# Sums of weight blocks run one row ahead, a third place for their higher parts, and earlier requests at the end of the pairs, in a one-layer fp32 kernel

## The chip, the cores and the metric

The kernel runs on one core of one Trainium2 chip. The metric is the device time of one execution in microseconds (us), the median of several; lower is better. TensorE multiplies matrices, VectorE and ScalarE work on elements, GpSimd (POOL) and SyncE (SP) ask for transfers here, each through a queue of its own, and 16 DMA engines carry the transfers out.

## The reference

One layer of a backbone for 512 latent and 128 context tokens (640 columns), model width 2048, all in float32. A combined projection makes the input of a gated convolution, queries, keys, values and two gates:

```python
h = rmsnorm(x, n1g) * (1 + sc1) + sh1
u = h @ w_in
glu_in, q, k, v, ga, gb = jnp.split(u, SPLITS, axis=-1)
conv_out = conformer_conv(glu_in, ...)      # a * sigmoid(gate), width 31, LayerNorm, silu, projection
att = latent_attention(rope_2d(q), rope_2d(k), v, ctx_k, ctx_v, sink)   # context_attention for context
mixed = (jax.nn.sigmoid(ga) * conv_out + jax.nn.sigmoid(gb) * (att @ w_attn_out)) @ w_out
x = x + g1 * mixed
x = x + g2 * expert_choice_ffn(modulated_rmsnorm(x), ...)               # 16 experts
```

There are 16 query heads and 4 key heads of 128. Latent queries read a window of 128 tokens to each side and 256 cached keys through a mask; context queries read context keys.

## The kernel before, in words

**Two parts for each number.** TensorE multiplies in a format that holds fewer bits than float32. So each operand is split: ScalarE casts it to the *higher part* (`hi`), VectorE subtracts that from the operand for the *lower part* (`lo`). A product is three matmuls: hi x hi, hi x lo, lo x hi. A matmul here is 128x128 weights by 320 columns, and the 640 columns are two halves.

**Stages.** 0 to 112 us: modulation, norm, and the first two weight units of the values. To 146 us or so: *value units* 2 and 3, 96 matmuls each (`dense`), whose results ScalarE copies (`v_out` into `vst`, L1169), TensorE transposes and ScalarE copies again (`v_tokens` into `vtk`, L1178); POOL stores both. Then eight *plain blocks* g = 0 to 7 (the keys, 48 matmuls each). Then 16 *pairs* v = 0 to 15, each with seven products p0 to p6 of 24 matmuls (`half_product`, L809 to L812): a scheme with seven half-size products in place of eight. Pairs 0 to 7 make queries, pairs 8 to 15 the gated convolution's input (*GLU pairs*). After the pairs: attention and gates (`stage_s`, 680 to 2213 us with the projections), then the experts.

**The forms.** The seven products need sums of parts of the activations: T1 = B12 - B11, T3 = B22 - B12, T2 = T3 + B11, T4 = B21 - T2, each of eight rows of 128x320. VectorE makes the sum of a row (`form_sum`, L1624, three operations, two for T2), ScalarE casts it (`form_hi`, L1199), VectorE lowers it (`form_lo`, L1632). `made` is the sum's tile (`t1s`, `t3s`, ...), which lies where the lower part goes. In T4 the sums overwrite activations (B12, "the kept block"), which POOL has stored to HBM before (`kept_block`) and fetches back after the pairs.

**The blocks' parts.** SP loads half weight units into four places `blk` (512 KB each). The higher part goes to `bhi`, two places, by ScalarE (`block_hi`, L1185, for whole blocks; `sum_hi`, L1195, for sums of blocks); the lower to `blo`, two places, by VectorE (`lower`, L1611). Product g uses place g % 2; ScalarE may cast for g when product g - 2 is done (`st_mm`). SP asks for the next blocks when VectorE has lowered the present ones.

**Rotary turns.** For each of 4 keys and 16 queries VectorE multiplies by cosines (`ra`, L1661) and sines (`rb`, L1663), POOL swaps quarters of `rb` into `rbs` by four transfers (L513), VectorE adds (`ro`, L1670), POOL stores `ro`. `rope_b` counts `rb`, `rope_swapped` the swaps, `rope_out` the sums, `rope_stored` the stores. For keys 0 to 3 this is `plain_turn` and `turn_end`, between blocks and forms; in pairs 1 to 8 two queries turn.

**Order.** Every engine's order is written by hand: ScalarE's list of casts and copies, VectorE's list of sums, lowerings and turns, POOL's and SP's lists of transfers, with semaphores between them.

**End of the pairs.** When p3 of the last pair is done, SP asks for the first weights of the gates (unit 40 with two units of modulation weights, `raw`). POOL asks for the kept block after p5, and after p6 (`MM_ALL`) for queries and keys (`load_keys`), mask, the convolution's input `zt` and values. TensorE's first gate unit runs the halves of the activations that need no kept block, waits for it, runs the scores `qk`, and the rest in parts between attention steps. VectorE's first softmax step (`maxima`, L1827) waits for the mask.

Of the kernel before, what the change touches and what calls it, by code (L numbers as in the profile page):

```python
# [4 lines left out]
F32 = mybir.dt.float32  # L5
# [8 lines left out]
KT = D // 128  # L14
# [72 lines left out]
def build(nc, a, out):  # L87
# [71 lines left out]
    qh, o = at("qh", [128, 2, N], F32, o)  # L159
    sm, o = at("sm", [128, 384], F32, o)  # L160
# [5 lines left out]
    mask, o = at("mask", [128, 384], F32, o)  # L166
# [7 lines left out]
    ro, o = at("ro", [128, N], F32, o)  # L174
    assert o <= Y0 + 15360
    gsig, o = at("gsig", [128, N], F32, Y0)
    zrow, o = at("zrow", [128, 2, N], F32, o)
    vst, o = at("vst", [128, N], F32, Y0 + 15360)
    vtk, o = at("vtk", [128, N], F32, o)
    e1, o = at("e1", [128, HALF], F32, Y0 + 15360)  # L180
    u2, o = at("u2", [128, HALF], F32, o)
    c2b, o = at("c2b", [128, N], F32, o)
    blk, o = at("blk", [128, 4, KH * 128], F32, o)
# [3 lines left out]
    t1hi, o = at("t1hi", [128, KH, HALF], F32R, R0)  # L187
    t1s, _ = at("t1s", [128, KH, HALF], F32, o)
    t1lo, o = at("t1lo", [128, KH, HALF], F32R, o)
    t3hi, o = at("t3hi", [128, KH, HALF], F32R, o)  # L190
    t3s, _ = at("t3s", [128, KH, HALF], F32, o)
    t3lo, o = at("t3lo", [128, KH, HALF], F32R, o)
    t2hi, o = at("t2hi", [128, KH, HALF], F32R, o)
    t2s, _ = at("t2s", [128, KH, HALF], F32, o)
    t2lo, o = at("t2lo", [128, KH, HALF], F32R, o)
    hls, _ = at("hls", [128, KT, N], F32, X0 + KT * N * 4)
    stmp, o = at("stmp", [128, KH * 128], F32, o)
    assert o <= Y0, (o, Y0)
# [197 lines left out]
    def sync_program(sp):  # L396
# [16 lines left out]
        def load_block(u, b):  # L413
            d, h = NKV + 2 * u + b // 2, b % 2
            sp.dma_start(blk[:, b, :], a["w_in"][d][:, KH * 128 * h:KH * 128 * h + KH * 128]).then_inc(blk_loaded[b], 16)
# [64 lines left out]
    def pool_program(pool):  # L480
# [15 lines left out]
        for n, src in enumerate((hhi, hlo)):  # L496
            pool.dma_start(b12_d[n], src[:, 0:KH, HALF:N]).then_inc(kept, 16)
# [9 lines left out]
        def rotate(n, dst, state=None):  # L507

            pool.wait_ge(rope_b, n + 1)
            settle()  # L510
# [5 lines left out]
            pool.dma_start(dst, ro[:, :]).then_inc(rope_stored, 16)  # L516
            if state is not None:
                pool.dma_start(state, ro[:, NL:N]).then_inc(rope_stored, 16)
# [1862 lines left out]
```

## Time and profile before

| | us |
|---|---|
| three runs | 3168.53, 3166.7, 3160.26 |
| median | 3166.7 |
| profiled execution | 3161.68, span 3160.1, granted clock 0.98 |
| TensorE busy | 2980.5 (94%) |
| VectorE busy | 2168.1 (69%) |
| ScalarE busy | 1422.5 (45%) |
| POOL busy | 288.8 (9%) |

The rows further down come from the trace of the profiled execution, counted from the span's start; 1.6 us of its time lie outside the span. An engine's name stands with a line number of the kernel. "out<-in" are the tiles written and read. What stands behind "<-" in brackets is what ended the idle time before an instruction. Matmuls are pipelined: one lasts longer in a row than the step from one to the next, so a wait shown is some 0.1 us too short.

### The profile page before, as it was taken

To read this page: it belongs to the slowest core of one execution; us is meant where nothing else is said; L and a number is where in the kernel's file an instruction comes from. 1 tells how busy PE (TensorE), PEld (TensorE's weight loads), DVE (VectorE), ACT (ScalarE), POOL (GpSimd) and SP (SyncE) were. 2 spreads that over 40 slices of the span, in tenths; PEclk is the share of its full clock that TensorE was granted. 3 is DMA by queue.
4 is the path that set the end of the run, shared out by engine and by line. 5 is a ranking of instruction groups with operands and counts; after the bars stand their busy time and mean duration, and the time that the engine had idled before them with its cause. 6 is when DMAs were issued, how large, how long until landed. Compare 5 with 4: busy or idle time off the path is not lost.

```text
span 3160.1 us, 50544 instructions
## 1 busy us (share of the span) xinstructions
PE 2980.5 (94%) x20058; PEld 2512.2 (79%) x20058; DVE 2168.1 (69%) x2392; ACT 1422.5 (45%) x1629; POOL 288.8 (9%) x448
## 2 busy tenths in 40 slices
PE   5799999989999999989999999699999999999995
PEld 4788999979999999989999998466666666666664
DVE  6477776656666666674244333899998999999995
ACT  3222233323333333333112112477777777777775
POOL 0011110011111110010011111000000000000000
PEclk9999999999999999999999999799999999999997
DMA  9633442274545454453345433899999999999994
GB/s 401 226 97 119 130 130 93 93 257 164 190 167 200 177 193 162 157 212 126 121 159 183 132 128 127 319 372 392 380 374 380 388 385 388 383 379 376 376 393 151
DMA packets 135492, 756.73 MB, mean 239 GB/s; under 512 B 17616, under 2 KB 32000, under 8 KB 60880
## 3 DMA queue, kind: packets, MB, share of 16 engines
q1 hardware_dynamic: 102992, 636.54, 52.7%
q0 software_dynamic: 32336, 117.83, 12.1%
q8 instruction: 124, 2.03, 0.3%
q14 instruction: 40, 0.33, 0.0%
HBM read 686.84 MB, written 60.91 MB: 237 GB/s over the span
## 4 chain that ended last, share of the span: by engine, by line
PE 69%; DVE 14%; DMA 7%; ACT 5%; issue 4%; POOL 0%; SPq 0%; ACTq 0%; DVEq 0%; POOLq 0%
PE pu L1078 24%; PE pu L727 10%; PE pu L729 10%; PE pu L728 10%; DVE elo L2156 4%; PE pt L705 2%; PE pt L908 2%; DMA blk<-in_w_in 2%; DVE blo L1611 2%; ACT ehi L1452 2%; DMA raw<-in_w_ada 2%; PE pu L809 1%; PE pu L812 1%; PE pu L811 1%; PE ps L878 1%
## 5 line engine op out<-in xcount | busy, mean ns | idle before, releaser
L2156 DVE TENSOR_TENSOR elo<-ering,ehi 128x2048 fp32r<-128x2048 f32 x384 | 874.8, 2288 | 108.0 <-ACT ehi L1452 104.4
L1452 ACT CAST ehi<-ering 128x2048 fp32r<-128x2048 f32 x384 | 731.6, 1912 | 238.7 <-PE pu L1078 238.6
L727 PE MATMUL pu<-hhi,whi 128*128 128x320 f32 x2176 | 691.9, 318 | 17.3 <-DVE hlo L1926 8.4
L729 PE MATMUL pu<-hhi,wlo 128*128 128x320 f32 x2176 | 674.7, 310 | 0.0
L728 PE MATMUL pu<-hlo,whi 128*128 128x320 f32 x2176 | 674.6, 310 | 0.0
L727 PEld LDWEIGHTS pu<-hhi,whi 128*128 128x128 f32 x2176 | 411.3, 189 | 27.1 <-issue 19.5
L728 PEld LDWEIGHTS pu<-hlo,whi 128*128 128x128 f32 x2176 | 411.4, 189 | 1.7
L729 PEld LDWEIGHTS pu<-hhi,wlo 128*128 128x128 f32 x2176 | 410.7, 189 | 0.0
L1078 PE MATMUL pu<-ehi,xhi 128*80 128x512 f32 x1024 | 322.0, 395 | 2.2
L1078 PE MATMUL pu<-ehi,xlo 128*80 128x512 f32 x1024 | 320.5, 394 | 0.0
L1078 PE MATMUL pu<-elo,xhi 128*80 128x512 f32 x1024 | 319.8, 393 | 0.0
L1539 DVE TENSOR_TENSOR wlo<-raw,whi 128x2048 fp32r<-128x2048 f32 x74 | 169.7, 2293 | 131.4 <-ACT whi L1111 130.8
L1078 PEld LDWEIGHTS pu<-ehi,xhi 128*80 128x80 f32 x1024 | 149.3, 148 | 90.0 <-DVE elo L2156 9.4
L1078 PEld LDWEIGHTS pu<-elo,xhi 128*80 128x80 f32 x1024 | 151.6, 148 | 85.5 <-issue 0.7
L1078 PEld LDWEIGHTS pu<-ehi,xlo 128*80 128x80 f32 x1024 | 151.5, 148 | 85.5 <-issue 0.7
L1871 DVE SCALAR_TENSOR_TENSOR ctmp<-zt,taps,ctmp 128x670 f32<-128x670 f32 x232 | 212.5, 916 | 8.5
L1111 ACT CAST whi<-raw 128x2048 fp32r<-128x2048 f32 x74 | 140.5, 1899 | 168.1 <-PE pu L729 148.7
L1611 DVE TENSOR_TENSOR blo<-blk,bhi 128x1024 fp32r<-128x1024 f32 x104 | 127.0, 1223 | 75.2 <-ACT bhi L1195 54.8
L809 PE MATMUL pu<-hhi,bhi 128*128 128x320 f32 x512 | 162.4, 317 | 12.3 <-DVE blo L1611 10.2
L1078 PE MATMUL pu<-ehi,hthi 128*80 128x512 f32 x512 | 162.7, 399 | 0.0
L811 PE MATMUL pu<-hlo,bhi 128*128 128x320 f32 x512 | 160.9, 314 | 0.0
L812 PE MATMUL pu<-hhi,blo 128*128 128x320 f32 x512 | 160.9, 314 | 0.0
(362 smaller groups left out, 4485.7 us busy)
## 6 DMA issues: line engine op xcount, KB each, us to landing
ering<-in_w_experts SPq DMA_DIRECT2D x384, 1024.0 KB, 7.9
raw<-in_w_ada SPq DMA_DIRECT2D x96, 1024.0 KB, 7.6
blk<-in_w_in SPq DMA_DIRECT2D x72, 512.0 KB, 4.0
raw<-in_w_in SPq DMA_DIRECT2D x34, 1024.0 KB, 4.9
raw<-in_w_attn_out SPq DMA_DIRECT2D x16, 1024.0 KB, 5.9
raw<-in_w_out SPq DMA_DIRECT2D x16, 1024.0 KB, 4.9
gates_tanh<-th POOLq DMA_DIRECT2D x32, 320.0 KB, 2.4
gl<-gates_tanh POOLq DMA_DIRECT2D x32, 320.0 KB, 3.5
```

Source lines behind the costliest of these rows:

```text
L727: nc.tensor.matmul(o, whi[:, dk, w:w + 128], hi[:, kt, cols], start=at_ == 0, stop=False)
L728: nc.tensor.matmul(o, whi[:, dk, w:w + 128], lo[:, kt, cols], start=False, stop=False)
L729: last = nc.tensor.matmul(o, wlo[:, dk, w:w + 128], hi[:, kt, cols], start=False, stop=at_ == kts - 1)
L809: nc.tensor.matmul(out, bhi[:, g % 2, w], right[:, k, :], start=first and k == 0, stop=False, skip_group_check=True)
L811: nc.tensor.matmul(out, bhi[:, g % 2, w], rest[:, k, :], start=False, stop=False, skip_group_check=True)
L812: last = nc.tensor.matmul(out, blo[:, g % 2, w], right[:, k, :], start=False, stop=k == KH - 1, skip_group_check=True)
L1078: last = nc.tensor.matmul(pu[0:SLOTS, 2 * (h % 2) + c, :], left, ring[:, j % AHEAD, w:w + 512], start=k == 0 and left is hi and ring is eh ...
L1452: nc.scalar.copy(ehi[:, j % AHEAD, :], ering[:, slot, :]).then_inc(ex_hi, 1)
L1539: nc.vector.tensor_tensor(wlo[:, dk, :], raw[:, slot, :], whi[:, dk, :].bitcast(F32), ALU.subtract).then_inc(lo_ready, 1)
L1611: nc.vector.tensor_tensor(blo[:, g % 2, :], src, bhi[:, g % 2, :].bitcast(F32), ALU.subtract).then_inc(sp_lo, 1)
L1871: nc.vector.scalar_tensor_tensor(out=dst, in0=ztf[:, ds(zb, CO)], scalar=w, in1=ctmp[:, :], op0=ALU.mult, op1=ALU.add).then_inc(conv_done, 1)
L2156: nc.vector.tensor_tensor(elo[:, j % AHEAD, :], ering[:, slot, :], ehi[:, j % AHEAD, :].bitcast(F32), ALU.subtract).then_inc(ex_lo, 1)
```

## The change

1. **Higher parts of blocks**: three places, g % 3; ScalarE waits for product g - 3. `lower` now waits itself for product g - 2, since `blo` keeps two places. In the pairs `sum_hi(v, 2)` moves ahead of the copy `first_sum(v)`.
2. **Forms**: sums of T1, T2 and T4 run one row ahead of their lowering. `t3s` moves to where it needn't wait for the value weights, so all T3 sums run right behind T1, with `plain_lo(0)` and `plain_lo(1)` between them; T2 follows when the value units are done.
3. **ScalarE in the value units**: the cast of unit 3 comes before `v_out(1)`; `v_out(2)` and `v_tokens(1)` come before the last T1 cast. The cast of unit 40 waits for p1 of the last pair in place of p3, and VectorE's lowering of it for p3.
4. **Stores of the kept block**: from ahead of the cosines, sines and value stores to behind the value stores, on POOL.
5. **Turns**: no `ro`; the sum is written into `rbs` in place. The wait for the earlier stores moves from VectorE's `turn_end` to POOL, ahead of the swap.
6. **End of the pairs**: SP asks for unit 40 and one modulation unit one product earlier, then waits for all products; POOL asks for queries, keys and values after p4, for kept block, mask and the second query after p5, all ahead of the last row of the gated input. TensorE's unit 40 runs its first 320 columns whole, then the scores, then the other 320, the kept block's part last (`opening`). VectorE's preparation of the convolution moves one step later.

Three places of the order. ScalarE, from the cast of value unit 2 on; before:

```order
L1111 CAST whi<-raw 128x2048
L1169 COPY vst<-pu 128x640 x2
L1178 COPY vtk<-pt 128x640
L1111 CAST whi<-raw 128x2048
L1199 CAST t1hi<-t1s 128x320 x8
L1169 COPY vst<-pu 128x640
L1178 COPY vtk<-pt 128x640
L1185 CAST bhi<-blk 128x1024 x2
```

and now:

```order
L1128 CAST whi<-raw 128x2048
L1186 COPY vst<-pu 128x640
L1128 CAST whi<-raw 128x2048
L1186 COPY vst<-pu 128x640
L1195 COPY vtk<-pt 128x640
L1218 CAST t1hi<-t1s 128x320 x7
L1186 COPY vst<-pu 128x640
L1195 COPY vtk<-pt 128x640
L1218 CAST t1hi<-t1s 128x320
L1202 CAST bhi<-blocks 128x1024 x3
```

The second cast of weights (unit 3) has moved ahead of the second value copy, the third value copy ahead of the last T1 cast, and a third block is cast.

VectorE around the first two key turns (`ro` or `rbs` is a turn's end, `ra` and `rb` its beginning, `blo` the lower part of a block); before:

```order
L1632 TENSOR_TENSOR t3lo<-t3s,t3hi 128x320
L1632 TENSOR_TENSOR t2lo<-t2s,t2hi 128x320
L1670 TENSOR_TENSOR ro<-ra,rbs 128x640
L1611 TENSOR_TENSOR blo<-blk,bhi 128x1024
L1661 TENSOR_TENSOR ra<-pu,cost 128x320 x2
L1663 TENSOR_TENSOR rb<-pu,sint 128x320 x2
L1624 TENSOR_TENSOR t3s<-hhi 128x320
```

and now:

```order
L1702 TENSOR_TENSOR rbs<-ra,rbs 128x640
L1654 TENSOR_TENSOR t3lo<-t3s,t3hi 128x320
L1654 TENSOR_TENSOR t2lo<-t2s,t2hi 128x320
L1694 TENSOR_TENSOR ra<-pu,cost 128x320 x2
L1696 TENSOR_TENSOR rb<-pu,sint 128x320 x2
L1633 TENSOR_TENSOR blo<-blocks,bhi 128x1024
L1702 TENSOR_TENSOR rbs<-ra,rbs 128x640
L1633 TENSOR_TENSOR blo<-blocks,bhi 128x1024 x2
```

The lower part of block 5 has moved behind the beginning of the second turn, the end of that turn ahead of the lower parts of blocks 6 and 7, and the sums of T3 are no longer here.

POOL's requests from the stored rows of the gated input (`glu_rows`) on; before:

```order
L574 DMA glu_rows<-zrow 128x640 x7
L571 DMA hhi<-kept_block 128x8x320
L571 DMA hlo<-kept_block 128x8x320
L574 DMA glu_rows<-zrow 128x640
L544 DMA qh<-q_rot 128x640
L531 DMA ktg<-k_rot 128x640
L532 DMA ktg<-in_cache_k 128x256
L577 DMA mask<-in_mask 128x384
L581 DMA zt<-glu_rows 128x8x512
L581 DMA zt<-glu_rows 128x8x128
L537 DMA vg<-v_tok 128x640
L538 DMA vg<-in_cache_v 128x256
```

and now:

```order
L585 DMA glu_rows<-zrow 128x640 x7
L548 DMA qh<-q_rot 128x640
L535 DMA ktg<-k_rot 128x640
L536 DMA ktg<-in_cache_k 128x256
L541 DMA vg<-v_tok 128x640
L542 DMA vg<-in_cache_v 128x256
L580 DMA hhi<-kept_block 128x8x320
L580 DMA hlo<-kept_block 128x8x320
L581 DMA mask<-in_mask 128x384
L548 DMA qh<-q_rot 128x640
L585 DMA glu_rows<-zrow 128x640
L589 DMA zt<-glu_rows 128x8x512
```

Keys and values now stand ahead of the kept block, and the mask right behind it.

The core of the diff:

```diff
-    ro, o = at("ro", [128, N], F32, o)
-    bhi, o = at("bhi", [128, 2, KH * 128], F32R, o)
+    bhi, o = at("bhi", [128, 3, KH * 128], F32R, o)
...
+    t3s, _ = at("t3s", [128, KH, HALF], F32, R0)
+    t3lo, o = at("t3lo", [128, KH, HALF], F32R, R0)
...
-        sp.wait_ge(st_mm, product(FAST - 1, 3) + 1)
+        sp.wait_ge(st_mm, product(FAST - 1, 2) + 1)
...
+                    if i == 0 and k == 0 and b == 1:
+                        sp.wait_ge(st_mm, MM_ALL)
...
         pool.wait_ge(h_lo, KT)
-        for n, src in enumerate((hhi, hlo)):
-            pool.dma_start(b12_d[n], src[:, 0:KH, HALF:N]).then_inc(kept, 16)
...
             pool.wait_ge(rope_b, n + 1)
+            if state is None or stored:
+                pool.wait_ge(rope_stored, stored)
...
-            pool.dma_start(dst, ro[:, :]).then_inc(rope_stored, 16)
+            pool.dma_start(dst, rbs[:, :]).then_inc(rope_stored, 16)
...
         for n in range(NKV):
             store_v(n)
+        for n, src in enumerate((hhi, hlo)):
+            pool.dma_start(b12_d[n], src[:, 0:KH, HALF:N]).then_inc(kept, 16)
         for n in range(NKV):
-            rotate(n, kT_d[n], out["k"][n])
+            rotate(n, kT_d[n], out["k"][n], 32 * n)
...
             if m == CT - 1:
+                pool.wait_ge(st_mm, product(FAST - 1, 4) + 1)
+                pool.wait_ge(sp_lo, product(FAST - 1, 5) + 1)
+                pool.wait_ge(s_made, 4 * FAST)
+                load_keys(0)
+                load_values(0)
                 pool.wait_ge(st_mm, product(FAST - 1, 5) + 1)
                 for n, dst in enumerate((hhi, hlo)):
                     pool.dma_start(dst[:, 0:KH, HALF:N], b12_d[n]).then_inc(b12_loaded, 16)
+                pool.dma_start(mask[:, :], a["mask"]).then_inc(tabs_loaded, 16)
+                load_q(0, 1)
...
+        def opening(c, k0, k1):
+
+            for at_ in range(k0, k1):
+                kt = (at_ + KH * c) % KT
+                if c and kt == 0:
+                    pe.wait_ge(b12_loaded, 64)
...
-            if g >= 2:
-                act.wait_ge(st_mm, g - 1)
-            nc.scalar.copy(bhi[:, g % 2, :], blk[:, b, :]).then_inc(sp_hi, 1)
+            if g >= 3:
+                act.wait_ge(st_mm, g - 2)
+            nc.scalar.copy(bhi[:, g % 3, :], blk[b]).then_inc(sp_hi, 1)
...
-            act.wait_ge(st_mm, g - 1)
-            nc.scalar.copy(bhi[:, g % 2, :], src).then_inc(sp_hi, 1)
-
-        def form_hi(form, k, n):
-            act.wait_ge(t_made, n + 1)
+            act.wait_ge(st_mm, g - 2)
+            nc.scalar.copy(bhi[:, g % 3, :], src).then_inc(sp_hi, 1)
...
-        act.wait_ge(st_mm, product(FAST - 1, 3) + 1)
+        act.wait_ge(st_mm, product(FAST - 1, 1) + 1)
         split_hi(*raw_use(G_S, 3, US, 0, 0), QN + GN, 0)
...
         def lower(g, src):
 
+            if g >= 2:
+                vec.wait_ge(st_mm, g - 1)
             vec.wait_ge(sp_hi, g + 1)
...
-            vec.wait_ge(rope_stored, 32 * n if n < NKV else 16 * n + 16 * NKV)
-            nc.vector.tensor_tensor(ro[:, :], ra[:, :], rbs[:, :], ALU.add).then_inc(rope_out, 1)
+            nc.vector.tensor_tensor(rbs[:, :], ra[:, :], rbs[:, :], ALU.add).then_inc(rope_out, 1)
...
+        first_form(0)
         for k in range(KH):
-            form_1(k)
-        plain_lo(0)
-        plain_lo(1)
+            if k + 1 < KH:
+                first_form(k + 1)
+            form_lo("T1", k, k)
+        for k in range(KH):
+            third_form(k)
+            if k == 3:
+                plain_lo(0)
+            if k == 6:
+                plain_lo(1)
         vec.wait_ge(dense_mm, NKV + CREDIT)
...
-                    if i == 0 and k == 0 and x == 0:
-                        conv_rows()
+                    if i == 0 and k == 0:
+                        if x == 0:
+                            split_lo(*raw_use(G_S, 3, US, 0, 1), QN + GN + 1, 1)
+                        elif x == 1:
+                            conv_rows()
```

## Rows read from the trace of the kernel before

**Rows 1.** Windows: us; busy us (count) of PE, PEld, DVE, ACT, POOL; clock; DMA share; GB/s.

```profile
112.00:265.00 153.00, 129.02 (x822) 126.52 (x821) 101.01 (x171) 41.27 (x62) 19.08 (x36) 0.93 0.34 106
172.00:202.00 30.00, 30.00 (x206) 30.00 (x206) 22.54 (x44) 6.82 (x11) 5.82 (x12) 1.00 0.36 106
```

**Rows 2.** What PE waited for, 112 to 265: total us, times, longest.

```profile
PE pu L809 <- DVE blo L1611: 9.4, 5, 4.1
PE pt L794 <- ACT vtk L1178: 6.8, 1, 6.8
PE pu L809 <- DVE rb L1663: 4.5, 2, 2.5
PE pu L727 <- issue: 3.1, 1, 3.1
```

**Rows 3.** Timeline of PE: start, us, operation, idle time before it and what ended it.

```profile
135.04 0.39 PE L727 MATMUL pu<-hhi,whi 128*128 128x320 f32 x1 [3.08 <-issue]
...
264.82 0.39 PE L809 MATMUL ps<-t2hi,bhi 128*128 128x320 f32 x1 [0.24 <-DVE blo L1611]
...
474.43 0.39 PE L809 MATMUL ps<-t2hi,bhi 128*128 128x320 f32 x1 [0.59 <-DVE blo L1611]
...
626.07 0.39 PE L809 MATMUL ps<-t2hi,bhi 128*128 128x320 f32 x1 [0.23 <-DVE blo L1611]
```

**Rows 4.** Windows, the first stretch at half clock (columns as in rows 1).

```profile
154.20:164.40 10.20, 7.36 (x28) 7.01 (x29) 7.56 (x14) 5.88 (x10) 2.15 (x4) 0.50 0.53 170
```

**Rows 5.** Timeline of ACT in the value units.

```profile
129.31 0.70 ACT L1169 COPY vst<-pu 128x640 f32<-128x640 f32 x1 [14.12 <-DMA out_v<-vst]
```

**Rows 6.** Timeline of DVE: lower part of unit 3, then two of eight T1 lowerings.

```profile
132.65 2.29 DVE L1539 TENSOR_TENSOR wlo<-raw,whi 128x2048 fp32r<-128x2048 f32 x1 [15.94 <-ACT whi L1111]
...
137.27 0.49 DVE L1632 TENSOR_TENSOR t1lo<-t1s,t1hi 128x320 fp32r<-128x320 f32 x1 [0.53 <-ACT t1hi L1199]
...
139.75 0.49 DVE L1632 TENSOR_TENSOR t1lo<-t1s,t1hi 128x320 fp32r<-128x320 f32 x1 [0.53 <-ACT t1hi L1199]
```

**Rows 7.** What PE waited for most, 265 to 475 (turn pairs).

```profile
PE pu L809 <- DVE blo L1611: 5.5, 8, 1.0
```

**Rows 8.** Timeline of DVE in one turn pair.

```profile
324.01 0.83 DVE L1670 TENSOR_TENSOR ro<-ra,rbs 128x640 f32<-128x640 f32 x1
...
329.84 1.23 DVE L1611 TENSOR_TENSOR blo<-blk,bhi 128x1024 fp32r<-128x1024 f32 x1
...
333.43 1.23 DVE L1611 TENSOR_TENSOR blo<-blk,bhi 128x1024 fp32r<-128x1024 f32 x1 [1.63 <-ACT bhi L1195]
336.70 1.23 DVE L1684 TENSOR_TENSOR stmp<-blk 128x1024 f32<-128x1024 f32 x1 [2.05 <-DMA blk<-in_w_in]
```

**Rows 9.** DMA issues, 325.5 to 333: out<-in, queue, count, KB each, median us to landing.

```profile
q_rot<-ro POOLq DMA_DIRECT2D x2, 320.0 KB, 3.9
rbs<-rb POOLq DMA_DIRECT2D x4, 80.0 KB, 2.1
```

**Rows 10.** Timeline of DVE in one GLU pair.

```profile
612.92 1.23 DVE L1611 TENSOR_TENSOR blo<-blk,bhi 128x1024 fp32r<-128x1024 f32 x1 [0.58 <-ACT bhi L1185]
```

**Rows 11.** What PE waited for, 640 to 680.

```profile
PE ps L878 <- DMA ktg<-in_cache_k: 8.3, 1, 8.3
PE pt L908 <- DMA vg<-in_cache_v: 1.5, 1, 1.5
```

**Rows 12.** Timeline of DVE after the pairs: the first softmax step.

```profile
665.69 0.42 DVE L1827 TENSOR_REDUCE mx<-ps 128x1 f32<-128x256 f32 x1 [15.39 <-PE ps L886]
```

**Rows 13.** DMA, 652 to 654: packets, MB, share of a queue; one issue.

```profile
q1 hardware_dynamic: 88, 0.72, 89.1%
q0 software_dynamic: 91, 0.12, 19.4%
...
mask<-in_mask POOLq DMA_DIRECT2D x1, 192.0 KB, 10.6
```

**Rows 14.** DMA, 639 to 662: packets, MB and rate of all queues.

```profile
DMA packets 3121, 8.98 MB, mean 390 GB/s; under 512 B 188, under 2 KB 2236, under 8 KB 2501
```

More of the change, by code:

```diff
@@ L159, in build @@
     qh, o = at("qh", [128, 2, N], F32, o)
+    mask, o = at("mask", [128, 384], F32, o)
     sm, o = at("sm", [128, 384], F32, o)
@@ L574, in pool_program @@
             pool.dma_start(zr_d[m], zrow[:, m % 2, :]).then_inc(zrow_stored[m % 2], 16)
-        pool.wait_ge(st_mm, MM_ALL)
-        load_keys(0)
-        pool.dma_start(mask[:, :], a["mask"]).then_inc(tabs_loaded, 16)
         for b in range(2):
@@ L714, in row_out, with dense @@
                              stop=True).then_inc(ada_turned, 1)
-        def dense(d, p, dk, pk, hi, lo, k0, k1, off, kts, turned=0):
-            for at_ in range(k0, k1):
-                kt = (at_ + turned) % kts
+        def dense(d, p, dk, pk, hi, lo, k0, k1, off, kts):
+            for kt in range(k0, k1):
                 w = off + kt * 128
@@ L808, in half_product @@
                 w = slice(128 * k, 128 * k + 128)
-                nc.tensor.matmul(out, bhi[:, g % 2, w], right[:, k, :], start=first and k == 0, stop=False,
+                nc.tensor.matmul(out, bhi[:, g % 3, w], right[:, k, :], start=first and k == 0, stop=False,
                                  skip_group_check=True)
-                nc.tensor.matmul(out, bhi[:, g % 2, w], rest[:, k, :], start=False, stop=False, skip_group_check=True)
+                nc.tensor.matmul(out, bhi[:, g % 3, w], rest[:, k, :], start=False, stop=False, skip_group_check=True)
                 last = nc.tensor.matmul(out, blo[:, g % 2, w], right[:, k, :], start=False, stop=k == KH - 1,
@@ L910, in pv @@
             last.then_inc(att_pv, 1)
+        def opening(c, k0, k1):
[3 more added lines that the diff above has]
+                    pe.wait_ge(b12_loaded, 64)
+                w, cols, o = slice(128 * kt, 128 * kt + 128), slice(c * HALF, c * HALF + HALF), pu[:, c, 0:HALF]
+                nc.tensor.matmul(o, whi[:, 0, w], hhi[:, kt, cols], start=at_ == 0, stop=False)
+                nc.tensor.matmul(o, whi[:, 0, w], hlo[:, kt, cols], start=False, stop=False)
+                last = nc.tensor.matmul(o, wlo[:, 0, w], hhi[:, kt, cols], start=False, stop=at_ == KT - 1)
+            if c and k1 == KT:
+                last.then_inc(dense_mm, 1)
         for i in range(SN // US):
@@ L931, in tensor_program @@
                 for x in range(parts):
-                    k0, k1 = (base_k + (KT - base_k) * y // parts for y in (x, x + 1))
+                    k0, k1 = KT * x // parts, KT * (x + 1) // parts
                     after = k1 if x < 2 else k1 - 1
@@ L1230, in scalar_program @@
         v_out(0)
+        split_hi(*raw_use(G_Q, 1, U, 0, 3), 3, 1)
+        act.sem_inc(hi_ready, SKIP)
         v_out(1)
         v_tokens(0)
-        split_hi(*raw_use(G_Q, 1, U, 0, 3), 3, 1)
-        act.sem_inc(hi_ready, SKIP)
-        for k in range(KH):
-            form_hi("T1", k, k)
+        for k in range(KH - 1):
+            form_hi("T1", k)
         v_out(2)
         v_tokens(1)
+        form_hi("T1", KH - 1)
         plain_hi(0)
         plain_hi(1)
+        plain_hi(2)
         v_out(3)
@@ L1746, in vector_program @@
         vec.wait_ge(st_mm, 4 * PLAIN - 2)
+        fourth_form(0)
         form_4(0)
@@ L1810, in vector_program @@
                 sums_next(v + 1)
+        vec.wait_ge(st_mm, product(FAST - 1, 3) + 1)
         split_lo(*raw_use(G_S, 3, US, 0, 0), QN + GN, 0)
@@ L1907, in stage_s @@
                         conv(i, k, 1, 2)
-                    else:
+                    elif i or k or x == parts - 1:
                         conv(i, k, x, parts)
```

130 lines of the change are left out of this document (69 added, 61 removed).

## The prediction

> **What bounds the kernel now.** I read the table by windows first, since the change touches three stretches only. Between 112 and 265 us TensorE is busy for 129.0 of 153.0 us at a granted clock of 0.93, with VectorE at 101.0 us and the DMA engines at 0.34 [rows 1]. A table of what TensorE waited for shows where the rest went: 9.4 us for lower parts of blocks, 6.8 us for one copy on ScalarE, 4.5 us for the products with the sines, 3.1 us for the lower part of a weight unit, which the table calls "issue" [rows 2]. So here TensorE is short of parts that VectorE and ScalarE make in one long row.
>
> How much is there to win? In an undisturbed stretch TensorE starts 206 matmuls in 30.00 us at full clock; two are cut by the edges, so one step is 0.147 us [rows 1]. A value unit has 96 matmuls (14.1 us), a plain block 48 (7.04), a product 24 (3.52). From the end of the third value unit to the second product of pair 1 TensorE owes one unit, two groups of transpositions (1.1), eight blocks (56.3) and eight products (28.2): 99.7 us. That unit ended at 135.04 - 3.08 = 131.96, so the product could begin at 231.7; it begins at 264.82 [rows 3]. 33.1 us are lost: 23.8 in waits, the rest to the clock, which fell to half in three stretches behind waits; the first begins at 154.2 [rows 4].
>
> **Value units and blocks: 24.7 us.** ScalarE casts the fourth unit's weights behind a copy that waits until 129.31 for a store of the first unit's values [rows 5], itself queued behind the kept block's stores. The cast moves ahead of that copy, and those stores move back; either would do. Its weights are there and the second unit ends at about 116.6, so the higher part is done at 118.8, the lower part (2.29 us [rows 6]) at 121.1, and the 3.1 us go. VectorE starts the sums T1 at 121.1 instead of 135.2. One T1 row took 139.75 - 137.27 = 2.48 us, 0.53 of it waiting for the cast of its own row [rows 6]; run one row ahead the wait is covered and a row costs three sums and a lowering, 0.52 + 0.53 + 0.40 + 0.41 = 1.87. Seven rows end by 134, where ScalarE then copies the third unit and the transposed second (134.7 to 136.1, against 154.4 to 156.0). TensorE asks for that at 146.05: the wait of 6.8 us goes too.
>
> The T3 sums, which no longer need the space of the value weights, run from 137, with lower parts of blocks 0 and 1 between them at 144.1 and 149.6. The blocks then follow at TensorE's own pace: block 0 from 146.75, block 1 from 154.3 behind the last transposition, block 7 ends at 203.7. I followed every part that each block waits for; the nearest is the lower part of block 6, done at 187.2 and wanted at 189.6. It stands behind the second key turn, whose swap now waits until both stores of the first turn have landed. The kept block's two stores, moved behind the value stores, cover that wait no worse than before: 2.6 MB, issued near 156, and the first swap is asked for at 170.6.
>
> After the blocks VectorE has the longer row: T4 and the sums of pair 0 from 189.7, key turn 2 from 200.5 to 207.3, the lower part of the second product at 208.4, the sine products of key turn 3 at 210.0. TensorE wants to start that product at 207.2. So a wait of 2.9 remains, and three of 1.3, 1.4 and 1.0 behind it, with one stretch at half clock for 1.7 more. That is 8.3 of the 33.1; the second product of pair 1 begins at 240.1, a gain of 24.7. The bounds: if all waits for lower parts and sine products stay (9.4 + 4.5) and the clock's 1.7, 33.1 - 15.6 = 17.5; if only the first wait and the clock stay, 28.5.
>
> **Eight turn pairs: -1 us.** Each takes (474.43 - 264.82) / 8 = 26.2 us, against 7 x 3.52 = 24.6 of work [rows 3]. The largest of the waits is again for lower parts, eight within 5.5 us [rows 7]. A third place for the higher part lets ScalarE cast earlier. But here VectorE goes without a pause from the first turn's end at 324.01, where a swap landed, to the lower part at 329.84; that lower part lets the next block be asked for, and 336.70 is where it arrives and the sums begin [rows 8]. The casts aren't in this chain, so I give them nothing. The in-place turn moves a wait forward: POOL may swap the second turn of a pair only when the first turn's store has landed (VectorE waited for that at the turn's end), and queued behind that swap on POOL are its own store and all later turns. VectorE waits for it. The store takes 3.9 us and starts at about 324.9; the second turn's products are ready at 326.4; a swap takes 2.1 a part, about 4.1 for the four with their issue [rows 9]. The turn's end slips to about 333, just where the next lower part stands (333.43, after an idle 1.63 us). I take 0.1 us a pair: -1, from -5 (0.6 a pair, landings a little longer) to +3 (a third of the lower-part waits gone).
>
> **Six GLU pairs: 3.4 us.** (626.07 - 474.43) / 6 = 25.27 against 24.64 [rows 3]. Here VectorE does wait for the cast, 0.58 us ahead of the sixth product's lower part [rows 10]: ScalarE may not cast until the place is free. A third place removes it. 6 x 0.58 = 3.5; I take 3.4, from 0 to 4.
>
> **From the pairs to the attention: 4 us.** TensorE waits 8.3 us for keys [rows 11], which now land before the pairs end; unit 40 is computed without the kept block until 654.4, and the scores are done by 655.9. But the first maxima (665.69 before [rows 12]) also need the mask, and the mask stands in POOL's queue behind the kept block, 2.82 MB together. Beside them the first queue brings three weight loads, 3.15 MB, once all pairs are done (647.5). In a stretch where both queues are full, they moved 88 and 91 packets, but 0.72 and 0.12 MB [rows 13]: packet against packet, so the weights with their large packets come first. All of it at 390 GB/s [rows 14] takes 15.3 us, so the mask lands near 662.8, the maxima start 2.8 us earlier than before, the first transposition with them, and the wait of 1.5 for the values [rows 11] goes as well: about 4. The bounds are 0 (mask as late as before) and 10 (mask first, below).
>
> The Trainium skill, page "DMA: Bandwidth & Descriptors", section "Queues, rings and completion order", says that a DMA engine takes turns between queues by whole packets; the trace agrees, 88 packets against 91 [rows 13]. Were it equal bytes instead, the mask would land at about 645.5 + 2 x 2.82 / 0.39 = 660.0 and this term would be 7 instead of 4, the time 3130.
>
> **At nothing:** the new places of the blocks and tiles (same sizes and lines), the sums' new order in the pairs (the copy behind it comes 1.05 us later and is wanted 3 us later), VectorE's added waits for a free place of the lower part (ScalarE waited for the same event before). If the last is not covered it costs TensorE's wait once per product, which rival 1 holds.
>
> **Sum.** 24.7 - 1 + 3.4 + 4 = 31.1. The profiled run took 3161.7, so 3130.6. The median of the runs before is 5.0 above the profiled run; I go half of the way: 3133. Bounds: gains of 17.5 - 5 + 0 + 0 = 12.5 and 28.5 + 3 + 4 + 10 = 45.5. The forecast's own range is 3124 to 3142.
>
> **Rivals.**
> 1. VectorE's row, not the order of the casts, is the bound between 112 and 265: key turns return later than I place them, since each second swap waits for two stores, and lower parts 5 to 7 come behind. For it: VectorE is busy for 101 of 153 us and the clock falls behind each long wait [rows 1, 4], so a few missed margins of 2.4 us cost twice. Against it: about 14 us of T1 work leaves the crowded part. Half of the first term is lost: 3133 + 12 = 3145. If it gave back all but 7 us of the sum, no difference could be measured.
> 2. The kept block and the mask go ahead of the weights. Alone that queue moves 0.12 MB in 0.194 x 2 us [rows 13], 0.31 MB a microsecond: 2.82 MB take 9.1 us, mask at 654.7, maxima at once behind the scores at 656. The last term is 9 to 10: 3128. Against it: the packet counts.
> 3. The third place shortens every pair by a cast (1.05 us): 15 x 1.05 = 15.8 in place of 3.4 - 1, so 3120. For it: every pair shows waits for lower parts [rows 7]. Against it: the unbroken row of VectorE [rows 8].
> 4. Slower: the store of the first turn holds the swap of the second in the turn pairs. The turn's end is at 324.9 + L + 4.1 + 0.8 for a landing L; the lower part behind it must start by 336.70 - 1.23. That leaves L = 5.7, less three hand-overs of some 0.15 each: from 5.2 us on each pair grows by what L exceeds. Landings of 10.6 us are in this trace, where the engines are full (the mask's, [rows 13]); then 8 x 5.4 = 43, and a swap slowed in the same ratio (2.1 to 5.7) adds 8 x 3.6 = 29: 3133 + 72 = 3205. Against it: 3.9 us in the stretch itself [rows 9].
>
> **How the numbers follow.** Forecast 0.55, rival 1 0.20 (0.05 of it within the bound), rival 2 0.12, rival 3 0.08, rival 4 0.05. A measurement of this kernel can tell about 0.3% (9.5 us) from no change. Faster: 0.55 + 0.15 + 0.12 + 0.08 = 0.90; same 0.05; slower 0.05. With the same half step to the median, the bounds of the gains are 3119 and 3152. The range is 3117 to 3150: it takes in rivals 2 and 3 and nearly all of rival 1 (together with the forecast 0.85 to 0.9), and leaves out rival 4 and the worst of rival 1.
>
> **What would show it.** Right: no wait for a token copy, no "issue" wait near 132, T1 rows 1.87 us apart, the second product of pair 1 at about 240, turn pairs still 26 us, GLU pairs 24.7, the first maxima waiting for the mask near 660. Wrong: waits for lower parts of blocks 5 to 7 (rival 1), a mask near 655 (rival 2), turn pairs at 25 (rival 3) or at 30 and more with POOL waiting for stores (rival 4). The forecast as a whole falls if the stretch to the second product of pair 1 shrinks by less than 17 us.

## The result, and the profile after

The changed kernel takes 3151.3 us (median of 8 runs, 3142.5 to 3153.1) against 3164.6 before: a ratio of 0.9958, with an interval of 0.9948 to 0.9967. It is faster, by 13 us where 31 were forecast, and it lies 1 us above the range. The profiled execution has a span of 3148.1 us, 12.0 below that of before.

The starts of the second product of pairs 1, 9 and 15, which stood in [rows 3], divide the loss from the gain. In TensorE's timeline after (start, length, operation, idle time before it; the first line is the second product of pair 0):

```profile
210.11 0.38 PE L814 MATMUL pu<-t2hi,bhi 128*128 128x320 f32 x1 [3.35 <-DVE rb L1696]
...
240.82 0.39 PE L814 MATMUL ps<-t2hi,bhi 128*128 128x320 f32 x1 [1.05 <-DVE blo L1633]
...
465.93 0.39 PE L814 MATMUL ps<-t2hi,bhi 128*128 128x320 f32 x1 [0.20 <-DVE blo L1633]
...
614.58 0.31 PE L814 MATMUL ps<-t2hi,bhi 128*128 128x320 f32 x1
```

| stretch | before | after | gained | forecast |
|---|---|---|---|---|
| up to the second product of pair 1 | 264.82 | 240.82 | 24.0 | 24.7 |
| eight turn pairs | 209.61 | 225.11 | -15.5 | -1 |
| six GLU pairs | 151.64 | 148.65 | 3.0 | 3.4 |
| second product of pair 15 to the span's end, the rest of 12.0 | | | 0.5 | 4 |

The last row compares two single executions over some 2.5 ms, and executions of the changed kernel alone lie up to 10.6 us apart (3142.5 to 3153.1), so 0.5 can't be told from chance. One stretch gave back most of what the first had won. TensorE's waits in the first stretch (112 to 250; engine, line, what it waited for, total, times, longest) against [rows 2]:

```profile
PE pu L814 <- DVE rb L1696: 3.4, 1, 3.4
PE pu L814 <- DVE blo L1633: 2.5, 2, 1.7
PE ps L814 <- DVE blo L1633: 1.0, 1, 1.0
```

The waits of 6.8 and 3.1 us are gone, and what is left are the sine products of key turn 3 and the three small waits behind them. In the turn pairs (241 to 466) they have grown from the 5.5 of [rows 7] (9.3 with the second accumulator's) to 19.1:

```profile
PE pu L814 <- DVE blo L1633: 9.6, 7, 3.9
PE ps L814 <- DVE blo L1633: 9.5, 8, 3.1
```

That is 9.8 us more of waits, and the stretch lost 15.5. The waits are not all: TensorE's clock fell too, which the forecast had put at nothing here. The same matmuls kept it busy for 207.10 us in place of 200.54, at a mean granted clock of 0.96 in place of 1.00 (window, length, busy us and count of TensorE, clock, DMA share, GB/s; after, then before):

```profile
240.82:465.93 225.11, 207.10 (x1345) 0.96 0.42 122
264.82:474.43 209.61, 200.54 (x1345) 1.00 0.43 131
```

Before, no wait in this stretch was longer than 0.98 us and the clock stayed at its upper level (2.4 GHz). After, it fell to the lower one (1.2 GHz, 0.50) for some us behind three waits, of 1.97, 3.87 and 3.11 us. The longest of them, and the window behind it:

```profile
344.82 0.60 PE L814 MATMUL pu<-hhi,bhi 128*128 128x320 f32 x1 [3.87 <-DVE blo L1633]
```

```profile
345.00:349.00 4.00, 4.00 (x16) 0.50 0.63 213
```

So of the 15.5 us 8.9 are idle time (225.11 - 207.10 against 209.61 - 200.54) and 6.6 are work that took longer at the lower clock. One turn pair shows where the waits come from. VectorE (timeline; the rows of before are [rows 8]):

```profile
274.62 0.82 DVE L1702 TENSOR_TENSOR rbs<-ra,rbs 128x640 f32<-128x640 f32 x1
...
280.49 1.22 DVE L1633 TENSOR_TENSOR blo<-blocks,bhi 128x1024 fp32r<-128x1024 f32 x1
286.67 0.83 DVE L1702 TENSOR_TENSOR rbs<-ra,rbs 128x640 f32<-128x640 f32 x1 [4.96 <-DMA rbs<-rb]
287.41 1.22 DVE L1633 TENSOR_TENSOR blo<-blocks,bhi 128x1024 fp32r<-128x1024 f32 x1
288.55 1.22 DVE L1716 TENSOR_TENSOR stmp<-blocks 128x1024 f32<-128x1024 f32 x1
```

From the start of the sixth lower part (280.49) to the next sums VectorE needs 8.06 us; before it was 336.70 - 329.84 = 6.86 [rows 8]. VectorE stands for 4.96 us ahead of the second turn's end (286.67), which waits for the swap, and the lower part for the seventh product stands behind that; TensorE waits for it until 288.78. POOL's requests in the same pair (timeline; a store of the turned query, the second swap, the next store):

```profile
276.21 0.56 POOL L518 DMA_DIRECT2D q_rot<-rbs  x1 [3.48 <-DVE rbs L1702]
280.07 1.98 POOL L515 DMA_DIRECT2D rbs<-rb  x4 [3.29 <-DMA q_rot<-rbs]
288.28 0.56 POOL L518 DMA_DIRECT2D q_rot<-rbs  x1 [6.23 <-DVE rbs L1702]
```

The swap is asked for at 280.07, 3.0 us after its products were ready (276.21 + 0.82), since it waits for the store. And then it lasts: the transfers asked for between 279.9 and 282 (count, KB each, median us to landing) were

```profile
blocks<-in_w_in SPq DMA_DIRECT2D x2, 512.0 KB, 5.6
rbs<-rb POOLq DMA_DIRECT2D x4, 80.0 KB, 4.9
```

4.9 us for a part against 2.1 in [rows 9]. SyncE asks for one block behind a pair's last block sums, which stand ahead of the sixth lower part, and for the next behind that lower part. Before, all four parts had been asked for (327.04 to 329.03) ahead of both loads (329.4 and 331.1); now the first load is asked for at the same moment as the swap (280.0), and the second while its last parts are (281.7). The Trainium skill, page "DMA: Bandwidth & Descriptors", section "Queues, rings and completion order", says that each DMA engine takes turns between queues by whole packets. By that a small transfer would last longer beside a full second queue; these rows show the longer landing, and not the turns themselves.

### The profile page after: what moved, and what is told of

Same layout as the page of the kernel before. It is cut to its first block, busy times and chain, and to the rows that moved or that the text cites. A ratio compares the mean times of both kernels' runs of the same rounds, so it can differ in the third digit from the quotient of the medians.

```text
span 3148.1 us, 50666 instructions
## 1 busy us (share of the span) xinstructions
PE 2979.4 (95%) x20058; PEld 2513.4 (80%) x20058; DVE 2160.8 (69%) x2392; ACT 1419.4 (45%) x1629; POOL 288.1 (9%) x448
## 4 chain that ended last, share of the span: by engine, by line
PE 72%; DVE 11%; DMA 7%; issue 5%; ACT 3%; POOL 1%; SPq 0%; DVEq 0%; ACTq 0%; POOLq 0%
PE pu L1095 24%; PE pu L732 10%; PE pu L733 10%; PE pu L734 10%; DVE elo L2203 4%; PE pt L711 2%; PE pt L913 2%; DMA raw<-in_w_ada 2%; ACT ehi L1472 2%; PE pu L814 2%; PE pu L816 2%; PE pu L817 2%; DMA rbs<-rb 1%; PE ps L883 1%; PE ps L891 1%
## 5 line engine op out<-in xcount | busy, mean ns | idle before, releaser
L732 PE MATMUL pu<-hhi,whi 128*128 128x320 f32 x2144 | 680.8, 318 | 14.4 <-DVE hlo L1973 9.3
L734 PE MATMUL pu<-hhi,wlo 128*128 128x320 f32 x2144 | 664.6, 310 | 0.0
L733 PE MATMUL pu<-hlo,whi 128*128 128x320 f32 x2144 | 664.5, 310 | 0.0
L732 PEld LDWEIGHTS pu<-hhi,whi 128*128 128x128 f32 x2144 | 404.5, 189 | 23.5 <-issue 15.9
L733 PEld LDWEIGHTS pu<-hlo,whi 128*128 128x128 f32 x2144 | 404.6, 189 | 1.6
L734 PEld LDWEIGHTS pu<-hhi,wlo 128*128 128x128 f32 x2144 | 404.1, 188 | 0.0
L1095 PE MATMUL pu<-elo,hthi 128*80 128x512 f32 x512 | 159.9, 393 | 0.0
L1095 PE MATMUL pu<-ehi,htlo 128*80 128x512 f32 x512 | 159.8, 393 | 0.0
```

Source lines behind the costliest of these rows:

```text
L732: nc.tensor.matmul(o, whi[:, dk, w:w + 128], hi[:, kt, cols], start=kt == 0, stop=False)
L733: nc.tensor.matmul(o, whi[:, dk, w:w + 128], lo[:, kt, cols], start=False, stop=False)
L734: last = nc.tensor.matmul(o, wlo[:, dk, w:w + 128], hi[:, kt, cols], start=False, stop=kt == kts - 1)
L1095: last = nc.tensor.matmul(pu[0:SLOTS, 2 * (h % 2) + c, :], left, ring[:, j % AHEAD, w:w + 512], start=k == 0 and left is hi and ring is eh ...
```

## Experiments

Each ratio is to the kernel before, run beside it on the same chip (medians 3162 to 3163, where the changed kernel had 3164.6 beside it; so its gain is 13.3 us, and by the intervals a difference of two kernels in the table is uncertain by several us). The columns "turn pair" and "GLU pair" are the distances of the same matmuls as above, divided by 8 and 6; "start" is the second product of pair 1.

| kernel | us | ratio to before | start | turn pair | GLU pair |
|---|---|---|---|---|---|
| before | 3164.6 | 1 | 264.8 | 26.20 | 25.27 |
| after | 3151.3 | 0.9958 [0.9948, 0.9967] | 240.8 | 28.14 | 24.78 |
| e1_end_later | 3142.6 | 0.9933 [0.9916, 0.9949] | 240.7 | 27.37 | 24.65 |
| e2_two_places | 3159.6 | 0.9985 [0.9975, 0.9994] | 240.9 | 29.23 | 25.44 |
| e3_ro_two | 3135.0 | 0.9914 [0.9897, 0.9931] | 241.6 | 25.90 | 24.80 |
| e4_before_inplace | 3183.5 | 1.0060 [1.0043, 1.0076] | 267.7 | 28.50 | 25.18 |
| e5_kept_first | 3156.1 | 0.9981 [0.9972, 0.9991] | 248.9 | 27.98 | 24.77 |
| e6_swap_first | 3164.0 | 1.0006 [0.9997, 1.0016] | 244.3 | 29.64 | 24.65 |
| e7_mask_first | 3143.1 | 0.9941 [0.9925, 0.9958] | 243.0 | 26.15 | 24.87 |
| e8_row_first | 3135.5 | 0.9919 [0.9903, 0.9936] | 242.5 | 26.04 | 24.82 |
| e9_rows_singly | 3152.7 | 0.9967 [0.9955, 0.9979] | 242.9 | 28.27 | 24.72 |
| e10_sum_tile | 3136.6 | 0.9915 [0.9902, 0.9929] | 241.6 | 26.64 | 24.87 |
| e11_cast_back | 3156.7 | 0.9977 [0.9968, 0.9986] | 247.8 | 28.15 | 24.81 |

**e3_ro_two: the turn of before.**

```diff
+    ro, _ = at("ro", [128, N], F32, o - KH * 128 * 4)
...
-            if state is None or stored:
+            if state is not None and stored:
                 pool.wait_ge(rope_stored, stored)
...
+            if n >= NKV:
+                vec.wait_ge(rope_stored, 16 * n + 16 * NKV)
-            nc.vector.tensor_tensor(rbs[:, :], ra[:, :], rbs[:, :], ALU.add)
+            nc.vector.tensor_tensor((rbs if n < NKV else ro)[:, :], ra[:, :], rbs[:, :], ALU.add)
```

The tile `ro` lies in the third place of `bhi`, so in the same edit (its lines are left out here) products from block 6 to the second of pair 10 have two places again.

> The changed kernel with the turn of before in the turn pairs: the queries' sum has a tile of its own, which takes the third place's space from pair 0 to pair 10; the store is waited for at the turn's end again, on VectorE. Blocks and GLU pairs keep three places. Theory A: turn pairs 26.2 us, second swaps 3.6 us again in place of 6.2 to 7.4, so 15 us faster than the changed kernel, 3136. Rival C (the loss comes from elsewhere in the pairs): 28 us a pair, 3151.

25.90 us a pair and 3135.0: the whole loss of the turn pairs is gone, and the granted clock there is 1.00 again. Two things differ from the changed kernel, the turn and the third place; e2 and e4 below take them one at a time. TensorE's waits there (243 to 470), and the second swap of one pair in the transfers asked for between 276 and 280:

```profile
PE pu L824 <- DVE blo L1643: 3.9, 4, 1.1
PE ps L824 <- DVE blo L1643: 3.6, 4, 1.1
```

```profile
blocks<-in_w_in SPq DMA_DIRECT2D x1, 512.0 KB, 3.6
rbs<-rb POOLq DMA_DIRECT2D x4, 80.0 KB, 2.2
```

**e4_before_inplace: the in-place turn alone, in the kernel before** (the store from `rbs`, the wait ahead of the swap, no wait at the turn's end).

> The kernel before with the in-place turn alone (keys and queries: sum written into the swapped tile, the wait for the earlier stores on POOL ahead of the swap). Theory A: turn pairs grow from 26.2 to about 28.1 us, 15 us slower than before, 3180; the key turns cost at most 2 more. Rival B (it needs the third place): turn pairs stay at 26.2, 3165.

28.50 us a pair, 8 x 2.30 = 18.4 us more, and 2.9 more up to the second product of pair 1; 20 us slower in all, where 15 were expected, and 2 at most for the key turns. The in-place turn does it without any other edit.

**e2_two_places.** Places `g % 2` for products from block 6 to the last pair's third, `g % 3` outside, with the waits to match.

> The changed kernel with two places for higher parts from block 6 to the third product of the last pair, three outside; the in-place turn stays. Theory A: turn pairs stay at 28.1 us (within 0.4), GLU pairs go back from 24.8 to 25.3, so 3 us slower than the changed kernel, 3154. Rival B (the third place disturbs the turn pairs): turn pairs near 26.2, 12 us faster, 3139.

The GLU pairs went back to 25.44 as expected, but the turn pairs did not stay: 29.23. So rival B falls, and theory A lacked something: while the seventh lower part is late, a third place hides 1.1 us a pair. In the eight pairs VectorE waits for swaps as long as in the changed kernel (42.1 against 42.4 us), but lower parts wait for ScalarE's casts for 20.7 us in place of 7.1, and TensorE's clock is 0.94 in place of 0.96; about half of the 1.1 is that clock (busy 211.2 against 207.1 us).

**e1_end_later.**

```diff
             fast_lo(v, 5)
-            if turns:
-                turn_end(NKV + 2 * before + 1)
             vec.wait_ge(s_made, 4 * v + 4)
             fast_lo(v, 6)
+            if turns:
+                turn_end(NKV + 2 * before + 1)
```

> The changed kernel with one move on VectorE: in the turn pairs the end of the second turn (the in-place sum that waits for the swap) stands behind the lower part of the seventh product instead of ahead of it. Theory A (the changed kernel loses 15.5 us in the turn pairs, 28.1 us a pair against 26.2, because the second swap, which now waits for the first store, lands late and the lower part of the seventh product stands behind it): TensorE's wait for that lower part goes; the next sums still wait for blocks that share the engines with the swap (lower part five to sums: 7.3 us against 6.9 before and 8.1 now), so 26.6 a pair, 12 us faster than the changed kernel, 3139. Rival B (the third place or the earlier casts disturb the pairs, the turn is innocent): 28.1 a pair stays, 3151. Rival C (TensorE only meets blocks that arrive late): under 3 us gained.

27.37 us a pair where 26.6 were expected: 6 us of the expected 12 come in the turn pairs, and 7 to 9 in the medians. VectorE in one pair:

```profile
281.18 1.22 DVE L1633 TENSOR_TENSOR blo<-blocks,bhi 128x1024 fp32r<-128x1024 f32 x1
283.95 1.23 DVE L1633 TENSOR_TENSOR blo<-blocks,bhi 128x1024 fp32r<-128x1024 f32 x1 [1.55 <-PE pu L817]
286.90 0.82 DVE L1702 TENSOR_TENSOR rbs<-ra,rbs 128x640 f32<-128x640 f32 x1 [1.73 <-DMA rbs<-rb]
288.25 1.23 DVE L1716 TENSOR_TENSOR stmp<-blocks 128x1024 f32<-128x1024 f32 x1 [0.52 <-DMA blocks<-in_w_in]
```

The seventh lower part now waits for TensorE and not the other way. But the next sums stand behind the turn's end, which still waits for the swap (26.6 us in the eight pairs, against 42.4 in the changed kernel; 1.8 before), and only then for a block (4.7). Whether another order on VectorE would get the rest was not tried.

**e6_swap_first.** SyncE waits for the second swap (`rope_swapped`) ahead of a pair's last three block loads.

> The changed kernel with one wait more on SyncE: in the turn pairs the last three loads of a pair's blocks are asked for only when the second swap has landed, so swap and loads don't meet. Theory A (the swap takes 6.2 to 7.4 us in place of 3.6 since it meets these loads): second swaps take 3.6 us again, the wait of TensorE for the seventh product's lower part shrinks, but the blocks arrive about 1 us later for the next sums, which then hold the pair: 28 to 29 us a pair, 0 to 8 us slower than the changed kernel, 3151 to 3159. Rival (the late start of the swap alone makes the loss, loads don't matter): second swaps stay over 6 us.

Its second swaps take 2.1 us a part, beside loads asked for behind them (285 to 290):

```profile
blocks<-in_w_in SPq DMA_DIRECT2D x2, 512.0 KB, 5.1
rbs<-rb POOLq DMA_DIRECT2D x4, 80.0 KB, 2.1
```

So the loads were what made the swap long, as theory A had it. But 29.64 us a pair (28 to 29 expected) is the worst of all, and the whole is 13 us slower than the changed kernel where at most 8 were expected: VectorE's sums wait for blocks instead (295.52, 4.41 us), 9.2 us behind the sixth lower part at 286.36. Since this edit itself holds the loads back behind a swap that starts late, it doesn't tell what the late start would cost without a meeting and without loads held back.

```profile
286.36 1.22 DVE L1635 TENSOR_TENSOR blo<-blocks,bhi 128x1024 fp32r<-128x1024 f32 x1
...
295.52 1.23 DVE L1718 TENSOR_TENSOR stmp<-blocks 128x1024 f32<-128x1024 f32 x1 [4.41 <-DMA blocks<-in_w_in]
```

**e10_sum_tile: three places and no wait for the first store.**

```diff
+            sum_ = stmp if n >= NKV and (n - NKV) % 2 == 0 else rbs
...
+            rotate(2 * n + NKV, qT_d[2 * n], None, 32 * n + 32 * NKV, stmp)
+            rotate(2 * n + (NKV + 1), qT_d[2 * n + 1], None, None)
```

> The changed kernel in which the first query's turn of each pair writes its sum into the tile of the block sums (free between the third product's lower part and the next pair's sums), and the second one into the swapped tile in place; so no swap waits for a store, and three places for higher parts stay throughout. Theory A (the loss comes from the wait for the first store alone, and the third place is worth something in the turn pairs, 1.1 us a pair by the two-place run): second swaps 3.6 us, turn pairs 24.9 to 25.9 us, 18 to 25 us faster than the changed kernel: 3130 (3126 to 3134). Rival (the third place only covers part of the in-place turn's loss and is worth nothing without it): as e3_ro_two, 25.9 us a pair, 3135.

This is nearer to the rival: 26.64 us a pair (five pairs at 26.1 to 26.2, three at 27.3 to 27.7), no better than e3 with two places. With no late swap the third place shows no gain in the turn pairs: lower parts wait less for casts (9.5 us in the eight pairs against 26.6 in e3), but the next sums wait longer (24.5 against 11.0). The edit also makes the next sums wait for the first query's store, and three of those eight waits end at a store in the trace; so it is not a test of the third place alone. In the GLU pairs the gain stays.

**The first stretch: e5_kept_first, e11_cast_back, e9_rows_singly.** The first puts the kept block's stores back ahead of the tables, the second the cast back behind the copies, the third lowers each T1 row before the next sum.

> The changed kernel with the kept block's two stores back ahead of the cosines, sines and value stores. The prediction said of the 3.1 us ahead of the fourth value unit that either edit alone (cast moved, stores moved) removes them. Theory A: those 3.1 us stay away, but the second value copy waits for the first value store until about 129 again, so the T1 casts behind it begin 8 to 9 us later, TensorE waits 4 to 5 us for the first blocks, and the whole is 4 to 5 us slower than the changed kernel: 3155. Rival (the moved stores do nothing that the moved cast doesn't): 3151. Rival (the stores alone free the value units): the 3.1 us wait is back and more, 8 us slower.

> The changed kernel with the fourth value unit's cast back behind the second value copy and the first transposed copy (the stores of the kept block stay moved). The prediction said that moving the stores alone would remove the 3.1 us wait too. Theory A: it does, since the copy then waits only until 121; but the fourth unit's lower part ends near 126.7 instead of 120.7, T1 begins 5.7 us later, and 3 to 4 of them reach TensorE: 3155. Rival (the order of cast and copy is free once the stores have moved): 3151.

> The changed kernel with the T1 sums row by row again (each row lowered before the next is summed); all else stays. Theory A (the row ahead hides ScalarE's cast, 0.53 us a row, and the row on VectorE has about 2.4 us to spare before block 0 to 6 want their parts): seven rows by 0.53 make 3.7 us, 1 to 2 of them reach TensorE: 3153. Rival (VectorE has much to spare there): 3151. Rival (nothing to spare): 3155.

With either edit undone TensorE still doesn't wait ahead of the fourth value unit, as the prediction said. But each undoing costs 7 to 8 us at the second product of pair 1 and 5 to 7 in all, since T1 begins late: in e5 the copy ahead of the T1 casts waits for the value store again, in e11 the fourth unit's lower part comes first. ScalarE in e5:

```profile
116.45 1.90 ACT L1128 CAST whi<-raw 128x2048 fp32r<-128x2048 f32 x1 [1.70 <-PE pu L734]
128.84 0.69 ACT L1186 COPY vst<-pu 128x640 f32<-128x640 f32 x1 [10.49 <-DMA out_v<-vst]
```

In the changed kernel that copy starts at 120.88. The row ahead is worth 2.0 us at pair 1's second product: of 3.7 us on VectorE half was spare. In all it is 1 to 3 us, too little to tell from nothing by these medians.

**After the pairs: e7_mask_first, e8_row_first**, both on e3. In e7 the mask is asked for ahead of the kept block; in e8 the store of the last gated row as well, so that the kept block and the second query come behind it.

> The version with the queries' sum in a tile of its own (e3_ro_two) and the mask asked for ahead of the kept block. Theory Z (after the mask the convolution's input is the next late thing: its two loads land near 649, asked for only when the last row has landed behind the kept block, and VectorE waits for them ahead of the third softmax step): the first maxima start 9 us earlier, the later steps 1 us, 3134 in all. Rival M (the mask is the only bound there): 6 to 9 us faster, 3128.

> As e7_mask_first, and the last row of the gated input is stored ahead of the kept block's loads, so that the convolution's input can be asked for some 12 us earlier. Theory Z: its loads land near 640 in place of 649 and the third softmax step follows: 7 us faster than e3_ro_two, 3128 (3126 to 3131). Rival (the kept block, now behind, holds unit 40 instead): no faster than e7_mask_first.

In e7 the first transposition comes 9.5 us earlier behind the second product of pair 15 than in e3 (32.9 against 42.4), but the third 4.9 later (63.6 against 58.7), and the whole is 8 us slower; some 4 of that had gone before the second product of pair 15, which no edit explains. VectorE in e7:

```profile
630.70 0.42 DVE L1881 TENSOR_REDUCE mx<-ps 128x1 f32<-128x256 f32 x1 [5.72 <-PE ps L901]
...
659.55 0.63 DVE L1921 TENSOR_SCALAR ctmp<-zt,taps,convp 128x670 f32<-128x670 f32 x1 [15.99 <-issue]
...
661.05 0.42 DVE L1881 TENSOR_REDUCE mx<-ps 128x1 f32<-128x256 f32 x1
```

It waits 16 us with the third maxima behind. The row names no releaser, but the instruction reads the convolution's input (`zt`), whose two loads are asked for from 643.2 on, when the last row's store has landed behind the kept block; the second lasts 15.4 us (9.9 in e3), which ends at that time. The next weights are asked for beside them, at 645.6, as the earlier steps have called them sooner (behind the second product of pair 15 by 44.2 us, against 54.2 in e3). In e8 TensorE waited for the kept block instead (620 to 670), the third transposition comes 1.4 us earlier than in e3, and the time is that of e3:

```profile
PE pt L911 <- DVE pn L1906: 6.2, 2, 4.6
PE pu L934 <- DMA hlo<-kept_block: 5.9, 1, 5.9
```

In e7 theory Z named the next late thing rightly and sized it wrongly; in e8 its 7 us did not come, and the wait for the kept block is the one that the rival had named, though the time is 8 us better than e7's. The DMA share is 0.95 from 622 to 660 in e7 and above 1 from 621 to 652 in e8 (queues counted together): in these two runs what was put first was paid by what was put behind.

e3_ro_two (3135.0) and e10_sum_tile (3136.6) beat both kernels, by 13 to 16 us against the changed one; their intervals overlap, and e8's 3135.5 lies between them.

## Why the prediction was right or wrong

**Value units and blocks: right.** 24.0 against 24.7. The second product of pair 0 was put at 210.1 (a wish at 207.2 and a wait of 2.9) and starts at 210.11, with a wait of 3.35; the second of pair 1 at 240.82 (240.1). T1 rows are 1.86 us apart (123.86, 125.72 on VectorE; 1.87 forecast):

```profile
123.86 0.48 DVE L1654 TENSOR_TENSOR t1lo<-t1s,t1hi 128x320 fp32r<-128x320 f32 x1
...
125.72 0.48 DVE L1654 TENSOR_TENSOR t1lo<-t1s,t1hi 128x320 fp32r<-128x320 f32 x1
```

Rival 1 fell. "Either would do" holds of the 3.1 us alone; for the first term both were needed (e5, e11).

**Eight turn pairs: wrong, and this is the step that failed.** The prediction said: "a swap takes 2.1 a part, about 4.1 for the four with their issue", "The turn's end slips to about 333, just where the next lower part stands", "I take 0.1 us a pair". The place and the mechanism were named, and rival 4 held the same store, but the price was -15.5 in place of -1, outside its bound of -5. Three terms were mis-sized.

- *The start of the swap.* From the first sum's end to the second swap the forecast had 3.9 us; it is 280.07 - 275.44 = 4.6. The store itself was shorter than forecast, 3.3 us; its 3.9 is the median of two stores in [rows 9], and the one that counts took 3.0 there. What was missing are the hand-overs: the store is asked for 0.77 us after the sum, and the swap 0.6 us after the store's landing. The trace of before shows the first of them (the sum ended at 324.01 + 0.83):

```profile
325.62 0.56 POOL L516 DMA_DIRECT2D q_rot<-ro  x1 [3.19 <-DVE ro L1670]
```

- *The length of the swap.* With its issue it takes 286.67 - 280.07 = 6.6 in place of 4.1. Its price was read from where it stood, ahead of the block loads, and it was moved to where SyncE asks for them. Even at the start that the forecast gave it (328.8, four requests to 330.8) a load would have been asked for at 329.4, in its midst. Together the turn's end comes 3.2 us a pair later than forecast.
- *The clock.* Nothing was put down for it here, though the prediction had counted it behind the waits of the first stretch; it makes 6.6 of the 15.5 us.

Rival 4 had a slowed swap, but only with every engine full, and asked for a store of over 5.2 us with hand-overs of 0.15 each. The store took 3.3.

**Six GLU pairs: right.** 3.0 against 3.4; the wait of 0.58 in [rows 10] is gone. e2 shows that the third place does it (25.44 with two).

**Rival 3 fell**: the pairs did not come near 25 us, and in the turn pairs no run shows a gain of the third place on its own (e10 against e3), as the unbroken row of VectorE had suggested; but it hid 1.1 us a pair of the late swap (e2), which the forecast did not see.

**Pairs to attention: mis-sized.** The first maxima, in VectorE's timeline against [rows 12]:

```profile
652.84 0.42 DVE L1869 TENSOR_REDUCE mx<-ps 128x1 f32<-128x256 f32 x1 [14.69 <-DMA mask<-in_mask]
```

They wait for the mask, as forecast. From the pairs' end (635.7) that is 17.1 us in place of 15.3. In 636 to 653 both queues moved

```profile
DMA packets 2596, 6.41 MB, mean 377 GB/s; under 512 B 122, under 2 KB 2048, under 8 KB 2211
...
q0 software_dynamic: 2163, 3.25, 63.9%
q1 hardware_dynamic: 432, 3.15, 46.7%
```

6.41 MB where I had counted 5.97 (the second query and the last row's store move with the rest), at 377 in place of 390 GB/s: 17.0 us. Behind the second product of pair 15 the first transposition comes 1.4 us earlier than before, the third 1.8, the fourth only 0.6 (66.8 against 67.5); 0.5 is left of 4 at the span's end. Rival 2 fell twice: the mask didn't come first, and where it was made to (e7) the time didn't fall.

**The sum.** 24.0 - 15.5 + 3.0 + 0.5 = 12.0. With the failed term at -1 it would have been 26.5, and e3, which is nearly the change without that term, gained 3160.1 - 3130.8 = 29.3 in its profiled span (28.1 by medians on its chip). The direction held; the range did not, because the bound of -5 for the turn pairs came from a longer landing of the store and held neither the longer swap nor the clock. That the time still lies within the sum of the bounds (3152; the stated range ended at 3150) is luck: that bound stood for a first term of 17.5 and nothing from the GLU pairs and the end. The first term came nearly whole, and the turn pairs lost three times their bound.

## What to carry to other kernels

A transfer that is moved in time must be priced from what else is asked for at its new time, not from its old row; look up which queue issues what between its new start and end. Where a wait is moved to another engine, follow the instructions behind it there and on the engine that waits for them in turn, and count the hand-overs between engines, which were 1.4 us here. Where TensorE's waits grow, read its granted clock behind them: here that was two fifths of the loss. A tile saved (2560 bytes a partition) cost 15 us until a tile was lent that is idle at that moment. And where the DMA engines are busy throughout, as after the pairs in e7 and e8, an earlier place for one request was paid by another.

## What the runs showed of the hardware

Four 80 KB transfers inside the on-chip memory took 2.1 us each when they were asked for ahead of the block loads, and 4.9 each when asked for together with two 512 KB loads of another queue. A request on POOL followed its releaser by 0.6 us (a landing) to 0.8 us (VectorE's sum), and four requests took 1.98 us to issue; the two hand-overs of 1.4 us a pair are far more than the 0.1 us that the forecast gave a pair. In the turn pairs TensorE's granted clock stayed at 1.00 with no wait over 0.98 us before; behind waits of 1.97, 3.87 and 3.11 us it was at 0.50 for some us after.
